# Transposing the softmax weights of both attention passes by transfers on ScalarE's queue instead of on TensorE

## The chip, the cores and the metric

The kernel runs on the 8 cores of one Trainium2 chip. Every core computes one of the 8 sequences of the batch by itself; the cores exchange nothing. The time is that of the slowest core, in microseconds of the device. On each core five engines run their own instruction streams and meet at semaphores: TensorE (PE, matrix products), VectorE (DVE), ScalarE (ACT), GpSimd (POOL) and SyncE (SP), which issues transfers. All transfers run on 16 DMA engines of the core, whichever engine has issued them.

## The reference

The model has two layers over 4096 tokens of width 1024. Each layer has a mixing part (gated MLP and convolution in the first, a state-space layer in the second), then cross-attention into 256 memory tokens with 4 heads, then a SwiGLU feed-forward part. The change touches only the attention:

```python
def cross_attention(xn, memn, wq, wk, wv, wo):
    q = (xn @ wq).reshape(bn, s, CA_HEADS, CA_HEAD_DIM)
    k = (memn @ wk).reshape(bn, m, CA_HEADS, CA_HEAD_DIM)
    v = (memn @ wv).reshape(bn, m, CA_HEADS, CA_HEAD_DIM)
    sc = jnp.einsum('bshd,bmhd->bhsm', q, k).astype(jnp.float32) * (CA_HEAD_DIM ** -0.5)
    p = jax.nn.softmax(sc, axis=-1).astype(v.dtype)
    o = jnp.einsum('bhsm,bmhd->bshd', p, v).reshape(bn, s, D_MODEL)
    return o @ wo
```

## The kernel before

**Stages.** The 4096 tokens are cut into `NT` = 8 blocks of 512. The kernel goes over all blocks in passes: the first layer's mixing part ("L0"), the first attention pass ("C0", `li` = 0, about 583 to 875 us), the first feed-forward part ("F0"), the state-space layer ("L1"), the second attention pass ("C1", `li` = 1, about 2043 to 2340 us) and the second feed-forward part ("F1"). Between passes the activations `x` (features on the partitions, tokens along the free axis) go out to device memory and come back, by transfers on SP's queue; weights come by POOL's queue.

**Attention, folded.** Keys and values have been multiplied with their projections beforehand, so a block `u` needs two large products: the scores of each head, `xn` times `cm` (64 matmuls of 128x512, `pe_scores`), and the output, `cpt` times `cvw` (64 matmuls of 128x512 in 8 groups `("cvo", li, u, dc)`, `pe_cross`).

**Between the two products.** The scores come out with 128 tokens on the partitions and 4 heads x 256 memory tokens along the free axis, for each of four token groups `b`. DVE takes the maxima (`dve_max`), ACT the exponentials into `ce` (`act_exp`), DVE divides by the sum and writes the weights `cp` in bf16 (`dve_weights`; `cp0a` and `cp0b` are the first pass's buffers for `b` = 0, 1 and 2, 3, `cp1a` and `cp1b` the second's). The output product contracts over the memory tokens, so the weights have to be transposed first: `pe_turn` does 8 transposes of 128x128 per group into PSUM (L937) and `act_turn` copies the 128x1024 result into `cpt` (L1331). A block has 32 transposes and 4 copies; there are 16 blocks in all.

**Order.** Each engine's order is written out by hand. For block `u`, PE does (`pe_ahead`, then `pe_cross`): the 32 transposes of `u`, the scores of `u + 1`, four sums of squares for the norm of block `u + 2` (L703), two groups of the output product, four more sums, six groups of the output product. ACT does the four copies of `u`, then the exponentials of `u + 1` for the groups 0 to 2, four squares of `u + 2`, the exponentials of group 3, four squares and the factor `rstd` of the norm. DVE does the softmax of `u + 1`, then adds the output of `u` to the residual `x` (L1452), with the norm of `u + 2` (L1443, writes `xn`) in the middle. There are exceptions at the ends: block 0 of each pass is transposed ahead of its product with the preceding pass's last output product in between, and in the last block (`u` = 7) no scores of a next block stand between the transposes and the product that needs them.

**What holds what.** `cpt` has a single buffer for the four groups, so it can be overwritten only when the product of block `u - 1` has ended. `cp` also has a single buffer for each group: `dve_weights` of block `u + 1` waits until group `b` of block `u` has been read. PE's product waits once for the last of the four copies, `A["ev", "t", li, u, 3]`. Semaphores of compute engines count instructions; a transfer raises its own semaphore by 16 when it has landed.

Of the kernel before, what the change touches and what calls it, by code (L numbers as in the profile page):

```python
# [7 lines left out]
BF16 = mybir.dt.bfloat16  # L8
AF = mybir.ActivationFunctionType
# [6 lines left out]
NT = SEQ // T  # L16
# [87 lines left out]
class Kernel:  # L104
# [8 lines left out]
    def build(self):  # L113
# [16 lines left out]
        with self.st as st:  # L130
# [135 lines left out]
            self.kab_out = self.sig("kab_out")  # L266
            self.cm_in = self.sig("cm_in")
            self.cvw_in = self.sig("cvw_in")
            self.gu_in = [self.sig("gu_in%d" % k) for k in range(11)]
            self.dn_in = [self.sig("dn_in%d" % k) for k in range(4)]  # L270
            self.l1_in = {k: self.sig("l1_%s_in" % k) for k in ("wi", "w1", "rot", "w2", "kab", "wo")}
# [655 lines left out]
            self.group(pe, ("s", li, u, b, half), "a", lambda dc: self.xn[:, dc, b * 128:(b + 1) * 128],  # L927
                       lambda dc: cm[:, 2 * half:2 * half + 2, dc, :], 8, first=first)

    def pe_turn(self, pe, li, u, b):  # L930

        P, V = self.P, self.V
        cp = self.ca[li][3][b // 2]
        pb = self.open(pe, ("t", li, u, b), "a").bitcast(BF16)
        pe.wait_ge(V.s, V["p", li, u, b])
        for hm in range(8):
            i = pe.transpose(pb[:, hm * 128:(hm + 1) * 128], cp[:, b % 2, hm * 128:(hm + 1) * 128], self.ident_bf[:])  # L937
        i.then_inc(P.up(("t", li, u, b)))

    def cross_next(self, li, u):  # L940

        if u + 2 < NT:
            return ("C%d" % li, u + 2)
        return ("F%d" % li, 0) if u == (6 if li == 0 else 7) else None

    def pe_ahead(self, pe, li, u):

        for b in range(4):
            self.pe_turn(pe, li, u, b)
        if u + 1 < NT:  # L950
            for b in range(4):
                self.pe_scores(pe, li, u + 1, b)

    def pe_cross(self, pe, li, u):
        P, A = self.P, self.A
        cvw, cpt = self.ca[li][1], self.ca[li][4]
        if u > 0:
            self.pe_ahead(pe, li, u)
        nxt = self.cross_next(li, u) if (li, u) != (1, 0) else None
        late = u + 1 == NT or (li, u) == (0, 0)  # L960
        if nxt is not None and not late:
            self.pe_sums(pe, nxt, range(0, 4))
        if u == 0:
            pe.wait_ge(self.cvw_in.s, self.cvw_in[li])
        pe.wait_ge(A.s, A["ev", "t", li, u, 3])
        for dc in range(8):
            if nxt is not None and not late and dc == 2:
                self.pe_sums(pe, nxt, range(4, 8))
            self.group(pe, ("cvo", li, u, dc), "v", lambda hm: cvw[:, hm, dc * 128:(dc + 1) * 128], lambda hm: cpt[:, hm, :], 8)
        if nxt is not None and late:  # L970
            self.pe_sums(pe, nxt, range(8))
        if li == 0:
            self.pe_states(pe, u)
# [345 lines left out]
                             accum_out=self.cst[:, 1, b % 2, k:k + 1]).then_inc(A.up(("ev", "s", li, u, b, half)))  # L1319

    def act_turn(self, a, li, u, b):
        P, A = self.P, self.A
        cpt = self.ca[li][4]
        a.wait_ge(P.s, P["t", li, u, b])
        if (li, u, b) == (0, 0, 0):
            a.wait_ge(self.V.s, self.V["ga", NT - 1, 3])
        elif (li, u, b) == (1, 0, 0):
            a.wait_ge(P.s, P["y", NT - 1, 3])
        elif u > 0 and b == 0:
            a.wait_ge(P.s, P["cvo", li, u - 1, 7])  # L1330
        a.activation(cpt[:, :, b * 128:(b + 1) * 128], self.bank_of(("t", li, u, b)).bitcast(BF16).rearrange("p (h n) -> p h n", h=8),  # L1331
                     AF.Copy).then_inc(A.up(("ev", "t", li, u, b)))

    def act_cross(self, a, li, u):
        if (li, u) == (1, 0):
# [461 lines left out]
    def dve_weights(self, v, li, u, b):  # L1797
        P, V, A = self.P, self.V, self.A
        ce, cp = self.ca[li][2], self.ca[li][3][b // 2]
        v.wait_ge(A.s, A["ev", "s", li, u, b, 1])  # L1800
        self.chain(v, v.reciprocal(self.cst[:, 2, b % 2, :], self.cst[:, 1, b % 2, :]))
        if u > 0:
            v.wait_ge(P.s, P["t", li, u - 1, b])
        for k in range(4):
            v.tensor_scalar(cp[:, b % 2, k * 256:(k + 1) * 256], ce[:, b % 2, k * 256:(k + 1) * 256], self.cst[:, 2, b % 2, k:k + 1], None,  # L1805
                            ALU.mult).then_inc(V.up(("p", li, u, b)))
# [253 lines left out]
```

## Time and profile before

| | |
|---|---|
| time, median of 3 runs | 3283.64 us (3281.16 to 3525.7) |
| profiled execution: its time, and the span of its slowest core | 3281.64 us, 3280.0 us |
| spans of the 8 cores | 3258.1 to 3280.0 us |
| mean granted clock of TensorE | 0.980 to 0.984 of 2.4 GHz |
| PE busy | 3122.4 us, 95% of the span |
| DVE, ACT, POOL busy | 1389.0, 1155.1, 415.2 us |
| the 512 transposes of both passes, one of them | 219 ns (median) |
| the 64 copies into `cpt` | 60.4 us of ACT, 1035 ns each |

A matmul's duration counts from its start to its end, and matmuls overlap: 64 matmuls of 379 ns each take 13.98 us, not 24. So stretches of PE are read by start times. The page's second part shows the span in 40 slices of 82 us; the two attention passes are slices 8 to 11 and 26 to 29:

```profile
PE   6799998899999999999999897899999999999998
DVE  7644444788322223223223986566322223223222
ACT  4465555454313213222321333555213122222311
DMA  8577776533971021201114667585701001101100
```

A digit is a busy share in tenths (9 is 90% or more); the DMA row is the mean over the 16 DMA engines. Times in the rows below are microseconds from the start of the span on the slowest core unless they say ns.

### The profile page before, as it was taken

The numbers are of one execution on the slowest core, as the hardware profiler recorded it, in microseconds if no ns is written. First come the engines' busy times: TensorE is split into PE (matmuls) and PEld (weight loads), VectorE is DVE, ScalarE is ACT, GpSimd is POOL, SyncE is SP. The second block draws the span as 40 slices with busy tenths as digits, with TensorE's granted clock in tenths as the row PEclk, the third lists the DMA queues.
The fourth block names the chain that finished last, engine by engine and source line by source line (L and its number), as shares of the span: only waits on it lengthen the run. The fifth ranks groups of instructions, "written<-read, shape, count | busy, mean of one in ns | idle before, by whom it ended". The sixth has DMA issues, their size and how long they took to land.

```text
span 3280.0 us, 49450 instructions; the slowest of 8 cores (3258.1 to 3280.0 us)
## 1 busy us (share of the span) xinstructions
PE 3122.4 (95%) x17213; PEld 1515.9 (46%) x17213; DVE 1389.0 (42%) x2373; ACT 1155.1 (35%) x2257; POOL 415.2 (13%) x429
## 2 busy tenths in 40 slices
PE   6799998899999999999999897899999999999998
PEld 3455565344444444444444554344444444444443
DVE  7644444788322223223223986566322223223222
ACT  4465555454313213222321333555213122222311
POOL 2111110100112012111210110000001011100100
PEclk9899999999999999999999998999999999999999
DMA  8577776533971021201114667585701001101100
GB/s 181 145 173 168 179 194 199 148 120 134 222 131 52 26 65 39 65 26 52 52 42 154 149 140 174 99 217 167 188 12 52 32 21 52 52 1 52 52 26 26
DMA packets 115167, 334.32 MB, mean 102 GB/s; under 512 B 33856, under 2 KB 46400, under 8 KB 107760
## 3 DMA queue, kind: packets, MB, share of 16 engines
q1 hardware_dynamic: 93456, 228.53, 21.6%
q0 software_dynamic: 21472, 102.64, 17.3%
q8 instruction: 146, 2.39, 0.3%
q14 instruction: 93, 0.76, 0.1%
HBM read 250.59 MB, written 125.63 MB: 115 GB/s over the span
## 4 chain that ended last, share of the span: by engine, by line
PE 81%; DVE 7%; DMA 4%; ACT 3%; issue 3%; SPq 2%; POOL 0%; DVEq 0%; ACTq 0%; POOLq 0%
PE ps L730 75%; SPq L319 2%; PE ps L878 2%; DMA scr_w<-w1rb 1%; ACT sq L1105 1%; DMA gy<-gys 1%; DVE xn L1443 1%; PE ps L787 1%; PE ps L703 1%; DMA l_wi<-l_w_in 1%; PE ps L937 1%; DVE cst L1794 1%; DVE cp0a L1805 0%; PE ps L804 0%; DVE rotp L1580 0%
## 5 line engine op out<-in xcount | busy, mean ns | idle before, releaser
L730 PE MATMUL ps<-xn,wgu 128*128 128x512 bf16 x5632 | 1227.1, 380 | 8.1 <-DMA wgu<-ffn_gu 5.0
L730 PEld LDWEIGHTS ps<-xn,wgu 128*128 128x128 bf16 x5632 | 551.6, 98 | 677.6 <-issue 16.0
L1842 DVE TENSOR_TENSOR hid<-scr,ps 128x512 bf16<-128x512 f32 x352 | 241.9, 687 | 915.5 <-PE ps L730 601.1
L730 PE MATMUL ps<-hid,wdn 128*128 128x512 bf16 x2816 | 610.7, 379 | 0.0
L1363 ACT ACTIVATE scr<-ps 128x512 f32<-128x512 f32 x352 | 210.2, 597 | 1041.9 <-PE ps L730 1041.5
L730 PEld LDWEIGHTS ps<-hid,wdn 128*128 128x128 bf16 x2816 | 275.4, 98 | 331.8
L1452 DVE TENSOR_TENSOR xB<-xB,ps 128x512 f32<-128x512 f32 x168 | 113.5, 686 | 367.5 <-PE ps L730 365.5
L730 PE MATMUL ps<-cm,xn 128*128 128x512 bf16 x1024 | 231.0, 383 | 8.6 <-DVE xn L1443 5.4
L730 PE MATMUL ps<-cpt,cvw 128*128 128x512 bf16 x1024 | 229.3, 383 | 7.5 <-ACT cpt L1331 7.5
L730 PE MATMUL ps<-xn,l_wi 128*128 128x512 bf16 x832 | 189.5, 387 | 21.3 <-DVE scr L1786 13.5
L722 POOL TENSOR_TENSOR rstd<-sq 128x512 f32<-128x512 bf16 x29 | 33.4, 1152 | 1190.6 <-ACT sq L1105 1157.3
L722 POOL TENSOR_TENSOR rstd<-rstd,sq 128x512 f32<-128x512 f32 x145 | 167.3, 1154 | 123.5 <-ACT sq L1105 115.5
L1452 DVE TENSOR_TENSOR xA<-xA,ps 128x512 f32<-128x512 f32 x104 | 70.3, 686 | 231.2 <-PE ps L730 230.8
L730 PEld LDWEIGHTS ps<-cm,xn 128*128 128x128 bf16 x1024 | 100.2, 99 | 132.2 <-issue 19.7
L730 PEld LDWEIGHTS ps<-cpt,cvw 128*128 128x128 bf16 x1024 | 100.1, 99 | 130.5 <-issue 14.4
L1105 ACT ACTIVATE sq<-xA 128x512 bf16<-128x512 f32 x232 | 130.2, 622 | 68.8 <-PE ps L703 40.5
L1318 ACT ACTIVATE ce<-ps,cst 128x256 f32<-128x256 f32 x256 | 118.5, 473 | 84.4 <-DVE cst L1794 68.0
L1363 ACT ACT_TABLE_LOAD x30 | 38.5, 1283 | 286.6 <-PE ps L730 284.2
L730 PEld LDWEIGHTS ps<-xn,l_wi 128*128 128x128 bf16 x832 | 82.9, 100 | 119.8 <-issue 29.9
L730 PE MATMUL ps<-gy,l_wo 128*128 128x512 bf16 x512 | 120.6, 397 | 13.6 <-DMA gy<-gys 6.4
L703 PE MATMUL ps<-sq,ones_bf 128*128 128x512 bf16 x216 | 74.3, 402 | 58.3 <-ACT sq L1105 41.8
L1443 DVE SCALAR_TENSOR_TENSOR xn<-xA,gv,rstd 128x512 bf16<-128x512 f32 x168 | 113.1, 746 | 21.8 <-ACT rstd L1123 21.6
(270 smaller groups left out, 2853.0 us busy)
## 6 DMA issues: line engine op xcount, KB each, us to landing
scr_res<-xB SPq DMA_DIRECT2D x68, 512.0 KB, 5.9
xA<-scr_res SPq DMA_DIRECT2D x52, 512.0 KB, 6.9
xB<-scr_res SPq DMA_DIRECT2D x52, 512.0 KB, 7.1
wgu<-ffn_gu POOLq DMA_DIRECT2D x22, 1024.0 KB, 15.1
scr_res<-xA SPq DMA_DIRECT2D x36, 512.0 KB, 2.8
xA<-x SPq DMA_DIRECT2D x32, 512.0 KB, 12.9
xB<-x SPq DMA_DIRECT2D x32, 512.0 KB, 10.2
scr_res<-xC POOLq DMA_DIRECT2D x32, 512.0 KB, 7.7
```

What stands on the lines that cost most here:

```text
L319: sp.dma_start(out=dst[32 * j:32 * j + 32, ph], in_=src[32 * ph:32 * ph + 32, 4 * j:4 * j + 4, :]).then_inc(sg.up(key, 16), 16)
L703: pe.matmul(pb, self.ones_bf[:], self.sq[:, dc % 4, :], start=dc == 0, stop=dc == 7).then_inc(P.up(("sqr",) + key + (dc,)))
L722: g.tensor_tensor(o, self.sq[:, 0, :] if dc == 1 else acc, self.sq[:, dc % 4, :], ALU.add).then_inc(G.up(("pre",) + key + (dc,)))
L730: i = pe.matmul(pb, lhs(k), rhs(k), start=k == 0, stop=k == n - 1)
L787: k = pe.matmul(pb[:, j * 256:j * 256 + 256], self.fp[:, dc, j * 128:j * 128 + 128], self.memn[n // 8][:, dc, :], start=dc == 0, stop=dc == 7)
L878: n = pe.matmul(pb[:, j * 128:(j + 1) * 128], self.conv[:, b, m].rearrange("p s c -> p (s c)"), hs[:, b, 32 - 4 * m:160 - 4 * m], start=m ...
L1105: a.activation(self.sq[:, dc % 4, :], self.x[s][:, dc, :], AF.Square).then_inc(A.up(("sq",) + key + (dc,)))
L1318: a.activation(ce[:, b % 2, k * 256:(k + 1) * 256], pb[:, h * 256:(h + 1) * 256], AF.Exp, bias=self.cst[:, 0, b % 2, k:k + 1], accum_out=s ...
L1363: a.activation(self.scr[:, hc % 2, :], self.bank_of(("ga", li, u, hc)), AF.Silu).then_inc(A.up(("ev", "ga", li, u, hc)))
L1443: v.scalar_tensor_tensor(self.xn[:, dc, :], self.x[s][:, dc, :], self.gv[:, gc + dc:gc + dc + 1], self.rstd[:], ALU.mult, ALU.mult).then_i ...
L1452: v.tensor_tensor(x, x, self.bank_of(key), ALU.add).then_inc(V.up(("x", ps, i, dc)))
L1842: v.tensor_tensor(self.hid[:, hc, :], self.scr[:, hc % 2, :], self.bank_of(("up", li, u, hc)), ALU.mult).then_inc(V.up(("hid", li, u, hc)))
```

## The change

PE no longer transposes: `pe_turn` is gone and `pe_ahead` begins with the scores of the next block. `act_turn` no longer copies from PSUM. In its place ACT issues, for each group `b`, one transfer that transposes the 128x1024 weights in `cp` into `cpt` (128 partitions x 8 x 128). It waits for the weights on DVE's semaphore, which PE did before, and for the end of the output product of block `u - 1`, as before. Each group has a semaphore `cpt_in[b]`. PE waits for all four ahead of the output product, and DVE waits for the one of its group before it overwrites `cp`. The order of everything else is the same, and 64 PSUM banks fewer are taken in turn.

```diff
--- before.py
+++ after.py
@@ -266,6 +266,7 @@
             self.kab_out = self.sig("kab_out")
             self.cm_in = self.sig("cm_in")
             self.cvw_in = self.sig("cvw_in")
+            self.cpt_in = [self.sig("cpt_in%d" % b) for b in range(4)]
             self.gu_in = [self.sig("gu_in%d" % k) for k in range(11)]
@@ -927,16 +928,6 @@
-    def pe_turn(self, pe, li, u, b):
-
-        P, V = self.P, self.V
-        cp = self.ca[li][3][b // 2]
-        pb = self.open(pe, ("t", li, u, b), "a").bitcast(BF16)
-        pe.wait_ge(V.s, V["p", li, u, b])
-        for hm in range(8):
-            i = pe.transpose(pb[:, hm * 128:(hm + 1) * 128], cp[:, b % 2, hm * 128:(hm + 1) * 128], self.ident_bf[:])
-        i.then_inc(P.up(("t", li, u, b)))
-
@@ -945,8 +936,6 @@
     def pe_ahead(self, pe, li, u):
 
-        for b in range(4):
-            self.pe_turn(pe, li, u, b)
         if u + 1 < NT:
@@ -962,7 +951,8 @@
-        pe.wait_ge(A.s, A["ev", "t", li, u, 3])
+        for b in range(4):
+            pe.wait_ge(self.cpt_in[b].s, self.cpt_in[b][li, u])
         for dc in range(8):
@@ -1319,17 +1309,16 @@
     def act_turn(self, a, li, u, b):
-        P, A = self.P, self.A
-        cpt = self.ca[li][4]
-        a.wait_ge(P.s, P["t", li, u, b])
+        P, V = self.P, self.V
+        cp, cpt = self.ca[li][3][b // 2], self.ca[li][4]
+        a.wait_ge(V.s, V["p", li, u, b])
         if (li, u, b) == (0, 0, 0):
-            a.wait_ge(self.V.s, self.V["ga", NT - 1, 3])
+            a.wait_ge(V.s, V["ga", NT - 1, 3])
         elif (li, u, b) == (1, 0, 0):
             a.wait_ge(P.s, P["y", NT - 1, 3])
         elif u > 0 and b == 0:
             a.wait_ge(P.s, P["cvo", li, u - 1, 7])
-        a.activation(cpt[:, :, b * 128:(b + 1) * 128], self.bank_of(("t", li, u, b)).bitcast(BF16).rearrange("p (h n) -> p h n", h=8),
-                     AF.Copy).then_inc(A.up(("ev", "t", li, u, b)))
+        a.dma_start_transpose(out=cpt[:, :, b * 128:(b + 1) * 128], in_=cp[:, b % 2, :]).then_inc(self.cpt_in[b].up((li, u), 16), 16)
@@ -1800,7 +1789,7 @@
         if u > 0:
-            v.wait_ge(P.s, P["t", li, u - 1, b])
+            v.wait_ge(self.cpt_in[b].s, self.cpt_in[b][li, u - 1])
         for k in range(4):
```

PE's order in the second pass, from the end of one block's output product (`cpt` with `cvw`) to the start of the next, before:

```order
L730 MATMUL ps<-cpt_91,cvw_87 128x512 x48
L937 MATMUL ps<-ident_bf,cp1a 128x128 x16
L937 MATMUL ps<-ident_bf,cp1b 128x128 x16
L730 MATMUL ps<-cm_86,xn 128x512 x64
L703 MATMUL ps<-sq,ones_bf 128x512 x4
L730 MATMUL ps<-cpt_91,cvw_87 128x512 x16
```

and with the change:

```order
L731 MATMUL ps<-cpt_91,cvw_87 128x512 x48
L731 MATMUL ps<-cm_86,xn 128x512 x64
L704 MATMUL ps<-sq,ones_bf 128x512 x4
L731 MATMUL ps<-cpt_91,cvw_87 128x512 x16
L704 MATMUL ps<-sq,ones_bf 128x512 x4
```

The two rows of transposes are gone and the scores (`cm` with `xn`) follow the product directly. ACT's order in the same block, from the norm factor to the first squares, before:

```order
L1123 ACTIVATE rstd<-rstd 128x512
L1331 ACTIVATE cpt_91<-ps 128x8x128 x4
L1318 ACTIVATE ce_88,cst<-ps,cst 128x256 x12
L1105 ACTIVATE sq<-xD 128x512 x4
L1318 ACTIVATE ce_88,cst<-ps,cst 128x256 x4
```

and with the change:

```order
L1113 ACTIVATE rstd<-rstd 128x512
L1321 DMA_TRANSPOSE cpt_91<-cp1a 128x8x128 x2
L1321 DMA_TRANSPOSE cpt_91<-cp1b 128x8x128 x2
L1308 ACTIVATE ce_88,cst<-ps,cst 128x256 x12
L1095 ACTIVATE sq<-xD 128x512 x4
L1308 ACTIVATE ce_88,cst<-ps,cst 128x256 x4
```

The four copies have become four issues of transfers at the same place; the exponentials of the next block (`ce`) and the squares (`sq`) stand behind them as before.

## Rows read from the trace of the kernel before

**Rows 1.** Page: the chain that ended last, by engine.
```profile
PE 81%; DVE 7%; DMA 4%; ACT 3%; issue 3%; SPq 2%; POOL 0%; DVEq 0%; ACTq 0%; POOLq 0%
```

**Rows 2.** Windows: the two attention passes (columns in the first line).
```profile
core 5: us, PE busy (x) PEld busy (x) DVE busy (x) ACT busy (x) POOL busy (x), PEclk, DMA share, GB/s
622.00:875.00 253.00, 235.78 (x1309) 111.83 (x1308) 185.02 (x327) 118.53 (x296) 30.32 (x29) 0.97 0.56 161
2060.00:2340.00 280.00, 268.43 (x1391) 125.61 (x1390) 165.88 (x349) 139.69 (x358) 12.90 (x19) 0.98 0.69 170
```

**Rows 3.** Timeline of PE, second pass, block 2: start us, us, what, count, [idle before].
```profile
2165.31 1.06 PE L937 MATMUL ps<-ident_bf,cp1a 128*128 128x128 bf16 x16
...
2167.10 13.98 PE L730 MATMUL ps<-cm,xn 128*128 128x512 bf16 x64
2180.91 1.49 PE L703 MATMUL ps<-sq,ones_bf 128*128 128x512 bf16 x4
2182.25 2.97 PE L730 MATMUL ps<-cpt,cvw 128*128 128x512 bf16 x13
```

**Rows 4.** Waits of PE, whole run: us in total, times, longest us.
```profile
PE ps L730 <- ACT cpt L1331: 7.5, 2, 4.7
```

**Rows 5.** Timeline of PE, transposes and first scores of the other blocks: [idle before <- releaser].
```profile
589.34 1.01 PE L937 MATMUL ps<-ident_bf,cp0b 128*128 128x128 bf16 x8 [4.72 <-DVE cp0b L1805]
...
594.93 0.38 PE L730 MATMUL ps<-cm,xn 128*128 128x512 bf16 x1 [0.28 <-DVE xn L1443]
...
642.00 0.38 PE L730 MATMUL ps<-cm,xn 128*128 128x512 bf16 x1 [0.83 <-DVE xn L1443]
...
2081.92 0.38 PE L730 MATMUL ps<-cm,xn 128*128 128x512 bf16 x1 [0.56 <-DVE xn L1443]
```

**Rows 6.** Timeline of PE, last block of each pass; start of the first feed-forward.
```profile
851.65 1.06 PE L937 MATMUL ps<-ident_bf,cp0a 128*128 128x128 bf16 x16
...
858.26 16.67 PE L730 MATMUL ps<-cpt,cvw 128*128 128x512 bf16 x64 [4.66 <-ACT cpt L1331]
...
907.53 50.47 PE L730 MATMUL ps<-xn,wgu 128*128 128x512 bf16 x224 [4.97 <-DMA wgu<-ffn_gu]
...
2321.27 1.06 PE L937 MATMUL ps<-ident_bf,cp1a 128*128 128x128 bf16 x16
...
2326.05 13.97 PE L730 MATMUL ps<-cpt,cvw 128*128 128x512 bf16 x64 [2.83 <-ACT cpt L1331]
```

**Rows 7.** Windows around the first pass's last wait (columns as in Rows 2).
```profile
851.60:858.30 6.70, 2.04 (x37) 1.90 (x35) 0.01 (x1) 6.41 (x7) 5.91 (x10) 0.90 0.92 196
858.30:862.00 3.70, 3.70 (x9) 1.25 (x10) 0.06 (x1) 0.00 (x0) 0.88 (x2) 0.50 0.96 162
```

**Rows 8.** Timeline of ACT, second pass, block 2.
```profile
2166.07 3.77 ACT L1331 ACTIVATE cpt<-ps 128x1024 bf16<-128x1024 bf16 x4 [9.40 <-PE ps L937]
...
2169.88 0.47 ACT L1318 ACTIVATE ce<-ps,cst 128x256 f32<-128x256 f32 x1
...
2179.70 2.18 ACT L1105 ACTIVATE sq<-xB 128x512 bf16<-128x512 f32 x4
```

**Rows 9.** Timeline of DVE, second pass, block 2.
```profile
2173.50 1.14 DVE L1805 TENSOR_SCALAR cp1a<-ce,cst 128x256 bf16<-128x256 f32 x4 [0.17 <-DVE cst L1801]
```

**Rows 10.** Windows, second pass, the 5 us after a `cvo` product (columns as in Rows 2).
```profile
2133.00:2138.00 5.00, 5.00 (x49) 3.24 (x47) 2.71 (x5) 3.92 (x5) 0.00 (x0) 1.00 1.04 254
```

**Rows 11.** Timeline of SP's queue: issues in second pass, in first pass, of 16 small transfers.
```profile
2135.57 10.54 SPq L299 DMA_DIRECT2D xA<-scr_res  x4
...
751.32 3.38 SPq L299 DMA_DIRECT2D xB<-scr_res  x4
...
525.04 10.13 SPq L313 DMA_DIRECT2D hsh<-hb  x16
```

**Rows 12.** DMA issues, median us to landing: whole run; second row only 830 to 860 us.
```profile
hsh<-hb SPq DMA_DIRECT2D x128, 32.0 KB, 2.3
...
xB<-scr_res SPq DMA_DIRECT2D x4, 512.0 KB, 24.6
```

## The prediction

> **What bounds the kernel now.** I read the chain of waits first: TensorE (PE) holds 81% of what ended last [rows 1], so a microsecond taken from PE counts unless something else becomes late. Then the two attention passes, the only stages touched: DVE is busy 185 of 253 us and ACT 119 in the first, 166 and 140 of 280 in the second, and the 16 DMA engines are busy 56% and 69% of the time [rows 2]. DMA is no idle resource there. Third, PE in one block of 512 tokens [rows 3]: 32 transposes from 2165.31 to 2167.10 (1.79 us), 64 score matmuls for the next block (13.8 us), four sums, and the product with `cpt` from 2182.25. From the end of one `cvo` product to the start of the next PE has 16.94 us. Of the waits on the old path, PE lost 7.5 us to the copies into `cpt` [rows 4] and 4.7 us to late weights `cp0b` [rows 5].
>
> **How the new path runs.** ACT issues four transfers of 128x1024 bf16 (256 KB, 1 MB a block) once `cvo` of the previous block has ended, because `cpt` has one buffer. PE does scores and sums meanwhile, and needs all four before its next product. So the time to hide them in is 16.94 - 1.79 = 15.15 us. Call x the time from the end of `cvo` to the last of the four landings; all depends on it.
>
> **x, bounded.** No transposing transfer is in the trace. Near side: the DMA engines moved 254 GB/s at a share of 1.04 [rows 10], which puts 1 MB at 4.1 us, and a 32 KB SBUF-to-SBUF transfer lands in 2.3 us [rows 12]: x = 6.4 us as an estimate. Far side: sixteen such transfers (512 KB in 256-byte pieces) took SP 10.13 us to issue [rows 11]; 1 MB at that pace is 20.3 us, with landing 22.6 us. As these engines are full just when the transfers start [rows 10], I double the moving part for sharing with SP's and POOL's queues: 2.3 + 8.2 = 10.5 us, and take x near 10 to 12 us in the steady blocks. That is nearer the near end because a 256 KB transfer is issued whole, not in 32 KB pieces, and below 15.15 us, so hidden.
>
> The Trainium skill's page "VectorE: DVE Perf Modes", section "The three transpose paths", speaks against the change: it lists 1309 ns for a 128x128 bf16 block through the DMA crossbar against 390 ns on TensorE, and its rules prefer TensorE where the result may land in PSUM. One after another the 32 blocks of a step would give an estimate of x = 41.9 us by that figure. No run here shows that figure yet.
>
> **The sum,** against the profiled execution's own 3281.64 us.
> - Steady blocks: blocks 2 to 6 of the first pass and 1 to 6 of the second, 11 in all, lose 1.79 us each [rows 3]: -19.7.
> - Blocks 0 and 1 of the first pass and block 0 of the second: PE's next scores already wait for `xn` behind the transposes (0.28, 0.83, 0.56 us, the first of several such waits each [rows 5]). Remove the transposes and PE waits for the same `xn` longer: 0. That takes the 4.7 us wait for `cp0b` too, because the norm for those scores stands behind these weights on DVE.
> - Last block of each pass: no scores are left to hide the transfers. Before, 858.26 - 851.65 = 6.6 us and 2326.05 - 2321.27 = 4.8 us from transposes to product [rows 6]. The second: x = 7 us with the loads over, +2.2, and since a wait of 4.66 us was followed by a granted clock of 0.50, the level of 1.2 GHz [rows 7], and the product then took 16.67 instead of 13.97 us [rows 6], +2.7. In the first DMA is congested (a load issued there lands in 24.6 us [rows 12], share 0.92 [rows 7]); I take x = 12, +5.4, of which 5.0 is taken back since PE waits 4.97 us for `wgu` at 907.53 anyway [rows 6]: +0.4. Together +5.3.
> - In block 0 PE then has one unbroken idle stretch where it had that wait between transposes [rows 5], which lowers the clock somewhat: +1 (between 0 and the 2.7 above).
> - ACT: four copies end 4.5 us after `cvo` (2166.07 + 3.77 against 2165.31 [rows 8]); four issues replace them. SP's plain issues of four loads took 3.38 us in the first pass, 10.54 us when the queues were full [rows 11]. Behind them wait the exponentials of the next scores, first at 2169.88, that is 4.6 us after `cvo`, and behind these the squares at 2179.70, for which PE's sums wait [rows 8]. The scores start at 2167.10, so with them right behind `cvo` the first exponential is due after 2.8 us; I take 3.4 us of issuing, the rest made up in ACT's short waits: 0. The copies themselves gave no time on the path apart from the 7.5 us of [rows 4], which lie in the last blocks and are counted there.
> - DVE writes the new weights over the old at 2173.50, 8.2 us after `cvo` [rows 9], 6.4 us once the transposes are gone, and now waits for the first transfer to have landed. The first quarter of x is about 2.3 + 2 us: 0. If it is late, the second half of the maxima for the next 128 tokens is queued behind it, and through them the exponentials.
> - Loads and stores share their engines with 16 MB more in all. SP loads a block's activations three blocks ahead in the code (`u + 3`), against a landing that even at its worst was 24.6 us [rows 12]: 0; without that cover the squares and PE's sums would be late.
>
> Sum: -19.7 + 5.3 + 1 = -13.4, so 3268.2 us for a profiled execution. The median shown, 3283.64 us, is 2.0 us above the profiled one; that makes 3270.2, and I write 3271. If all 16 blocks lost 1.79 us and the 7.5 and 4.7 us of waits went too, the gain would be 28.6 + 12.2 = 41 us, 1.3%. Faster by 2% (66 us) is out of reach of the mechanism; 2% is about what a measurement of this kernel can tell from no change.
>
> **Rivals.**
> 1. *x beyond the cover: slower.* Each steady block then costs x - 16.94 instead of -1.79 and the two last cost x each: 11 (x - 16.94) + 2x - 11.4 - 5.0 = 13x - 203. A wait of 2.83 us left the product at 13.97 us and one of 4.66 us made it 16.67 [rows 6], so from about 4 us on each steady block pays 2.7 more: 13x - 173. That is over +66 as soon as the waits reach 4 us, x = 19.2, which is 4.8 us a transfer. With the far bound, x = 22.6: +121, 3405 us. For it: full DMA engines [rows 10], and the pace of small pieces [rows 11]. Against: few and large instructions.
>  By the skill's 1309 ns, x = 41.9, the same formula gives an estimate of +372 us, about 3655.
> 2. *Late, but within 2%.* Either x is 16 to 19 us (13x - 203: +5 to +44), or ACT is held by its issues as SP was, 10.5 us: the squares, 9.8 us behind the first exponential [rows 8], come 20.3 us after `cvo`, when PE's sums are due at 13.8. That is 6.5 us of waiting, or about 3 if ACT makes up for its short waits in between; in 11 blocks +33 to +72, against -19.7: +13 to +52. About 3315. This is also the case in which the change does not free ACT as it says.
> 3. *More than the sum*: the waits go too and nothing comes in their place, 3283.6 - 41 = 3242.
>
> **Chances.** Forecast 0.49 (its own range 3256 to 3284); rival 1 0.25; rival 2 0.24; rival 3 0.02, still within 2%. So faster 0.01, same 0.74, slower 0.25. Range: 3255, the forecast with its exposed waits at nothing, to 3405, the far bound; left out are rival 3 and what rival 1 has beyond that bound, some 0.15.
>
> **What would show it.** Right: no transposes on PE and scores directly behind `cvo`; `cpt` landing before the sums end, gap from `cvo` to `cvo` near 15.2 us; first exponential within 3 us of the scores' start; waits of PE for DMA `cpt` only in the two last blocks, 7 and 12 us. Wrong: PE waiting for `cpt` in every block with the clock at 0.5 after it (rival 1); ACT idle between issues and late exponentials, PE waiting for `sq` (rival 2); DVE waiting for DMA before `cp`. The forecast falls with one number: x above 15 us.

## The result

The changed kernel is slower: a median of 3573.14 us over 4 runs (3524.04 to 3621.4) against 3283.71 us for the kernel before, run beside it on the same chip. The ratio is 1.0754, with a 95% interval of 1.0706 to 1.0802, or some 3531 us where the kernel before takes 3284. Some executions of most kernels here, two of these four among them, take longer on one die at a lower granted clock; every ratio in this document is formed without those. The forecast was 3271 us, its range ended at 3405. The profiled execution took 3524.04 us, 3522.2 on its slowest core; all eight cores ran at a granted clock of 0.942 to 0.948 (0.980 to 0.984 before).

The page of the changed kernel: busy time and instructions of each engine, the new queue (packets, MB, share of 16 engines), and the chain that ended last, which answers to [rows 1].

```profile
PE 3122.4 (89%) x16701; PEld 1492.1 (42%) x16701; DVE 1390.9 (39%) x2373; ACT 1092.4 (31%) x2193; POOL 415.7 (12%) x429
...
q10 hardware_dynamic: 67584, 16.79, 5.0%
...
PE 73%; ACTq 8%; DVE 8%; issue 3%; ACT 3%; DMA 2%; SPq 2%; DVEq 0%; POOLq 0%
```

Two things stand out. The ACT queue's issues, nothing before, hold 8% of the chain. And PE is busy for 3122.4 us, as long as before, with 512 instructions fewer: what the transposes freed, 28.6 us by the forecast's count, went into matmuls at the lower clock.

The waits (line waited at, releaser: us in total, times, longest), of PE and of ACT; the last row is from ACT's answer. They answer to [rows 4] and to the `xn` waits of [rows 5].

```profile
PE ps L704 <- ACT sq L1095: 188.4, 32, 23.1
PE ps L731 <- DMA cpt<-cp0b: 73.6, 1, 73.6
PE ps L731 <- DVE xn L1432: 24.0, 10, 8.4
...
PE ps L731 <- DMA cpt<-cp1b: 17.8, 1, 17.8
...
PE ps L731 <- ACT ce L1308: 12.7, 3, 10.2
...
ACT ce L1308 <- issue: 212.3, 8, 36.2
```

Before, the sums of squares waited 41.8 us for `sq`, and the other kinds 8.0 (`xn`), 7.5 (`cpt`) and 1.3 us (`ce`). So: squares +146.6, `cpt` +83.9 (91.4 less 7.5), `xn` +16.0, `ce` +11.4, together 258 us, against a span 242 us longer. The rest is smaller waits that shrank. The largest item was to be 0 in the forecast. The other seven cores show the same: 181 to 205 us for squares, 52.4 to 91.9 us for `cpt` in the last block of the first pass and 17.7 to 21.8 in that of the second.

One steady block (blocks 2 to 6 of the first pass and 1 to 6 of the second are meant by that), second pass: PE, then ACT's and SP's queues and ACT (start, us, [idle before <- releaser]). It answers to [rows 3] and [rows 8].

```profile
2330.78 10.52 PE L731 MATMUL ps<-cpt,cvw 128*128 128x512 bf16 x48
2341.14 13.98 PE L731 MATMUL ps<-cm,xn 128*128 128x512 bf16 x64
2366.43 2.14 PE L704 MATMUL ps<-sq,ones_bf 128*128 128x512 bf16 x4 [11.32 <-ACT sq L1095]
...
2341.38 4.62 ACTq L1321 DMA_TRANSPOSE cpt<-cp1a  x2
...
2343.43 7.08 SPq L300 DMA_DIRECT2D xB<-scr_res  x4
2346.08 11.03 ACTq L1321 DMA_TRANSPOSE cpt<-cp1b  x2
2357.21 0.47 ACT L1308 ACTIVATE ce<-ps,cst 128x256 f32<-128x256 f32 x1 [24.71 <-issue]
...
2365.66 0.62 ACT L1095 ACTIVATE sq<-xB 128x512 bf16<-128x512 f32 x1
```

The scores do follow `cvo` directly. But the four issues take from 2341.38 to 2357.11, and the first exponential runs 16.1 us after the scores' start, where before it ran 2.8 us after it [rows 3, 8]. The squares start 24.5 us after the scores' start instead of 12.6, and PE waits 11.32 us for them. The second pair of issues, beside SP's four loads, took 11.03 us; the first 4.62.

The duration of one issue by group (ns, minimum/median/maximum), and the quiet case in block 0 of the first pass, with its landing times (median us).

```profile
L1321 ACTq DMA_TRANSPOSE cpt<-cp0a x16: 1248/1486/25350, 589.0 to 932.1; - x16
L1321 ACTq DMA_TRANSPOSE cpt<-cp0b x16: 1286/3640/40229, 592.5 to 978.3; - x16
...
588.24 17.88 PE L731 MATMUL ps<-cm,xn 128*128 128x512 bf16 x64 [8.38 <-DVE xn L1432]
...
592.46 1.31 ACTq L1321 DMA_TRANSPOSE cpt<-cp0b  x1
...
cpt<-cp0a ACTq DMA_TRANSPOSE x2, 3.3
cpt<-cp0b ACTq DMA_TRANSPOSE x2, 3.7
```

With the queues nearly empty an issue costs 1.3 us (the first of these four took 2.0) and the transfer lands in 3.3 to 3.7 us. So neither explains 8 to 30 us by itself. But the four issues together took 6.2 us even here, from 589.01 to 595.17, more than the 3.4 us of the forecast.

The last block of the first pass, and the window of its wait (columns as in [rows 2]); it answers to [rows 6, 7].

```profile
930.69 1.07 POOL L677 DMA_DIRECT2D wgu<-ffn_gu  x2 [26.91 <-PE ps L831]
931.74 5.20 POOL L568 DMA_DIRECT2D scr_kab<-scr_kt  x8
...
938.01 61.33 ACTq L1321 DMA_TRANSPOSE cpt<-cp0b  x2
...
1003.71 6.56 PE L731 MATMUL ps<-cpt,cvw 128*128 128x512 bf16 x21 [73.59 <-DMA cpt<-cp0b]
...
930.00:1003.00 73.00, 0.11 (x2) 0.00 (x0) 0.00 (x0) 2.64 (x3) 7.89 (x13) 0.52 1.12 156
```

POOL starts feed-forward weights and eight copies into `scr_kab` as the transfers go out, and SP four loads of `xB` and a store to `scr_w`; two issues take 61.33 us, PE stands still, the DMA engines are full (1.12) and the clock is 0.52.

### The profile page after: what moved, and what is told of

Its sections match the earlier page's. It is cut to its first block, busy times and chain, and to the rows that moved or that the text cites. A ratio compares the mean times of both kernels' runs of the same rounds, so it can differ in the third digit from the quotient of the medians.

```text
span 3522.2 us, 48346 instructions; the slowest of 8 cores (3480.2 to 3522.2 us)
## 1 busy us (share of the span) xinstructions
PE 3122.4 (89%) x16701; PEld 1492.1 (42%) x16701; DVE 1390.9 (39%) x2373; ACT 1092.4 (31%) x2193; POOL 415.7 (12%) x429
## 4 chain that ended last, share of the span: by engine, by line
PE 73%; ACTq 8%; DVE 8%; issue 3%; ACT 3%; DMA 2%; SPq 2%; DVEq 0%; POOLq 0%
PE ps L731 68%; ACTq L1321 8%; SPq L320 2%; PE ps L879 1%; PE ps L704 1%; ACT ce L1308 1%; DVE xn L1432 1%; DMA gy<-gys 1%; DMA cpt<-cp0b 1%; DVE cst L1783 1%; PE ps L788 1%; ACT sq L1095 1%; SPq L314 1%; DVE cp0a L1794 0%; DVE cp1a L1794 0%
## 5 line engine op out<-in xcount | busy, mean ns | idle before, releaser
L731 PE MATMUL ps<-cpt,cvw 128*128 128x512 bf16 x1024 | 245.8, 403 | 92.0 <-DMA cpt<-cp0b 73.6
L704 PE MATMUL ps<-sq,ones_bf 128*128 128x512 bf16 x216 | 81.5, 443 | 201.8 <-ACT sq L1095 188.4
L704 PEld LDWEIGHTS ps<-sq,ones_bf 128*128 128x128 bf16 x216 | 21.4, 99 | 259.3 <-issue 249.1
```

Source lines behind the costliest of these rows:

```text
L704: pe.matmul(pb, self.ones_bf[:], self.sq[:, dc % 4, :], start=dc == 0, stop=dc == 7).then_inc(P.up(("sqr",) + key + (dc,)))
L731: i = pe.matmul(pb, lhs(k), rhs(k), start=k == 0, stop=k == n - 1)
```

## The experiments

All ratios are against the kernel before, run on the same chip. Each expectation defines its own theories A, B and so on. The first question is whether ACT is held by its issues because other traffic fills the queues, or whether transposing by transfer is slow by itself.

| Run | what it is | ratio, 95% interval |
|---|---|---|
| changed kernel | | 1.0754 [1.0706, 1.0802] |
| none | only block 0 of each pass is transposed | 1.0013 [0.9994, 1.0032] |
| plain_copy | plain transfers, same bytes, same place | 1.039 [1.0336, 1.0445] |
| quiet | some of the other traffic held back | 1.0291 [1.0221, 1.036] |
| half | half the bytes per transfer | 1.0468 [1.039, 1.0546] |
| copy3 | before, each copy of ACT three times | 1.0352 [1.031, 1.0395] |
| sp_issue | blocks 1 to 7 issued by SP | none, too few executions |
| sp_mid | steady blocks issued by SP, the others as before | 1.0088 [1.0063, 1.0113] |
| last_pe | last blocks as before | 1.0529 [1.0456, 1.0602] |
| only_last | only last blocks changed | 1.0271 [1.0232, 1.031] |
| only_last_gate | the same, POOL's last loads gated | 1.007 [1.0045, 1.0095] |
| before_sq | before, short squares | 0.9967 [0.9944, 0.999] |
| none_sq | none, short squares | 0.9982 [0.996, 1.0005] |

**Nothing in the transposes' place (none).** Blocks 1 to 7 of each pass are not transposed at all; their output products read block 0's weights. PE and DVE wait for block 0's transfers instead (not shown).

```diff
     def act_turn(self, a, li, u, b):
+        if u > 0:
+            return
```

> Leaves out every transposing transfer except those of block 0 of each pass (the later products read block 0's weights), so it shows what the removal of PE's transposes is worth when nothing takes their place. Theory A (the sum's gain was right, the loss is all in the transfers): 11 steady blocks lose 1.8 us each, the two last blocks lose 6.6 and 4.8 us of waiting, of which up to 5 come back at the wait for wgu: -20 to -31 us, a ratio to the kernel before of 0.990 to 0.994. Rival B (without its transposes PE is held by something else anyway, DVE or xn): ratio 0.998 to 1.003.

Ratio 1.0013, rival B's: no gain is there to be had. Five block periods of each pass, start to start of `cvo`, in the kernel before and then in this run (columns as in [rows 2]):

```profile
662.43:835.19 172.76, 164.15 (x937) 78.86 (x937) 138.27 (x248) 90.53 (x238) 13.99 (x12) 0.99 0.41 140
2150.64:2307.46 156.82, 156.25 (x837) 74.81 (x838) 101.83 (x217) 83.92 (x227) 4.89 (x9) 1.00 0.70 179
...
665.94:836.13 170.19, 157.96 (x776) 70.20 (x777) 138.84 (x248) 71.94 (x218) 14.04 (x12) 0.96 0.38 129
2152.77:2307.77 155.00, 150.90 (x678) 66.42 (x678) 101.94 (x217) 66.05 (x207) 4.91 (x9) 0.98 0.72 177
```

Five transposed blocks should give 5 x 1.79 = 9.0 us per pass. PE's busy time fell by 6.2 and 5.4 us, since the clock also fell (0.99 to 0.96, 1.00 to 0.98), and the periods by 2.6 and 1.8; idle time took the rest. The idle time is before the sums of squares: 1.99, 6.20, 1.64 us in three blocks of the first pass, where before it was 0.21, 4.40, 0.20. So something else sets when the squares are ready. In the first pass it is DVE. The block whose `cvo` ends at 677.11 us in the kernel before (its first transposes start there) and at 680.61 us in this run (the scores start there): DVE's first maxima and PE's sums, before and then in this run.

```profile
682.03 1.29 DVE L1794 TENSOR_REDUCE cst<-ps 128x2 f32<-128x512 f32 x2 [0.52 <-DVE tabA L1562]
693.08 1.93 PE L703 MATMUL ps<-sq,ones_bf 128*128 128x512 bf16 x4 [0.21 <-ACT sq L1105]
...
685.53 1.29 DVE L1785 TENSOR_REDUCE cst<-ps 128x2 f32<-128x512 f32 x2 [0.52 <-DVE tabA L1553]
696.58 2.14 PE L704 MATMUL ps<-sq,ones_bf 128*128 128x512 bf16 x4 [1.99 <-ACT sq L1095]
```

Both times the maxima start 4.92 us after the end of `cvo`, directly behind DVE's last additions to `x` and its work on the state-space tables (`zt`, `tabA`), and the sums 15.97 us after it. The earlier scores bring nothing; PE is only ready 1.79 us sooner. In the second pass, where DVE has no such tables, the first maximum follows the scores' start by 2.0 us in both kernels, so there the chain does move forward with the scores. But it ends only just in time: PE waits 0.28 to 2.98 us in four of five blocks, and short waits bring the clock down with them.

Over the whole first pass, from its first scores (568.03) to its last product's end (866.40), 9 us were gained, most of them in the last block, which no longer waits for transposes and copies. The wait for `wgu` behind it grew from 4.97 us [rows 6] to 15.94:

```profile
910.13 51.03 PE L731 MATMUL ps<-xn,wgu 128*128 128x512 bf16 x224 [15.94 <-DMA wgu<-ffn_gu]
```

Over the second pass, up to the next feed-forward's first product, 5.9 us were gained. Of these two executions the one without transposes ends 3.7 us sooner (spans 3276.3 and 3280.0 us); the interval of the ratio leaves room for 2 us.

**The hold of ACT without any transfer (copy3).** The kernel before, each copy done three times, one after the other (the waits between them are not shown), so that ACT is held where the issues stand.

```diff
+        for n in range(3):
             a.activation(cpt[:, :, b * 128:(b + 1) * 128], ..., AF.Copy)...
```

> The kernel before with each of ACT's copies into cpt done three times, no transfer involved: ACT is held about 9.5 us longer ahead of the exponentials in each block. In the changed kernel PE's wait for sq was the hold minus 4.5 us. If lateness of ACT alone makes such waits (theory A), each of the 11 steady blocks waits 6 to 8 us for sq here and the two last blocks 9 us more for cpt: ratio 1.025 to 1.045. Rival (ACT has slack, and the waits for sq in the changed kernel were late activations, slowed loads by SP): ratio 1.00 to 1.012.

Ratio 1.0352. Timeline of ACT and PE, first pass:

```profile
697.69 12.69 ACT L1334 ACTIVATE cpt<-ps 128x1024 bf16<-128x1024 bf16 x12 [9.40 <-PE ps L937]
710.28 0.47 ACT L1318 ACTIVATE ce<-ps,cst 128x256 f32<-128x256 f32 x1
...
720.68 1.62 PE L703 MATMUL ps<-sq,ones_bf 128*128 128x512 bf16 x3 [7.98 <-ACT sq L1105]
```

In the same block of the changed kernel ACT's four issues ended at 709.49, 12.8 us after the end of `cvo`, and PE waited 8.79 us. Held by copies instead, to 13.4 us after it, with not one transfer, PE waits 7.98 us, and 7.3 to 8.0 us in ten of the eleven steady blocks. It is the time that ACT is held that counts, not what holds it.

**Less to transpose (half).** Each transfer takes 4 of the 8 blocks of 128 columns, that is two of the four heads; the other half of `cpt` isn't written, and the output product reads the first half twice (that line is not shown).

```diff
-        a.dma_start_transpose(out=cpt[:, :, b * 128:(b + 1) * 128], in_=cp[:, b % 2, :])...
+        a.dma_start_transpose(out=cpt[:, 0:4, b * 128:(b + 1) * 128], in_=cp[:, b % 2, 0:512])...
```

> The changed kernel with transfers of half the size (two of four heads are transposed, 128x512, and the output product reads them twice). If the hold of ACT goes by the data that move ahead of it and in it (theory A): issues in a quiet queue 0.6 to 0.7 us instead of 1.3, the hold of a steady block falls to about half, from 13 to 28 us to 7 to 15, waits for sq from 8 to 23 us to 4 to 11; ratio 1.03 to 1.05. Rival (a fixed price per issue, or other traffic alone): ratio 1.065 to 1.075.

Ratio 1.0468. In the block just read, the issues took 3.36 and 3.78 us instead of 3.82 and 8.62, and the wait for squares was 3.49 us instead of 8.79. The wait for `cpt` in the first pass's last block hardly changed, 70.5 us: that one doesn't go by bytes of this queue. Nor does the price in a quiet moment: an issue took 1.19 us at the least, against 1.25, where 0.6 to 0.7 had been expected.

**The same bytes, not transposed (plain_copy).** Ordinary transfers of `cp` into `cpt`, so the product gets weights that are not transposed.

```diff
-        a.dma_start_transpose(out=cpt[:, :, b * 128:(b + 1) * 128], in_=cp[:, b % 2, :])...
+        a.dma_start(out=cpt[:, :, b * 128:(b + 1) * 128], in_=cp[:, b % 2, :].rearrange("p (h n) -> p h n", h=8))...
```

> ACT issues ordinary copies of the same bytes (256 KB from cp to cpt, without transposing, so the output product gets untransposed weights) in place of the transposing transfers, at the same places. Theory C (the crossbar's way of moving, small pieces and a sequencer that is held while they move, is what suffers from other traffic): an issue takes about 0.6 us, as SP's plain issues do, PE's waits for sq stay near the kernel before, ratio 0.99 to 1.01. Rival A' (any 1 MB burst on ACT's queue is held while SP's loads fill the engines): issues of 2 to 4 us each, ratio 1.03 to 1.08.

Ratio 1.039, within rival A' and outside theory C: about half of the loss is there for any transfer issued at this place, and the other half comes with the transposing. Its queue on the page, the durations of its issues, and PE's waits:

```profile
q10 hardware_dynamic: 66560, 16.78, 2.3%
...
L1321 ACTq DMA_DIRECT2D cpt<-cp0b x16: 657/1894/42034, 588.9 to 903.2; - x16
...
PE ps L704 <- ACT sq L1095: 114.1, 34, 22.3
PE ps L731 <- DMA cpt<-cp0b: 64.2, 3, 60.3
```

The same bytes take 2.3% of the 16 engines' time against 5.0%, and an issue of `cp0b` 0.66 us at least against 1.29. But the longest issue is still 42 us.

**The queues emptier (quiet).** SP's loads for a later block wait until the next block's transfers have landed, and POOL's last loads of feed-forward weights in the first pass wait for the transfers of block 7. SP's stores and POOL's other loads stay where they were.

> The changed kernel, but SP's loads of the next activations wait until the four transfers of the following block have landed, and POOL's last loads of wgu in the first pass wait for the transfers of block 7. Theory A (other transfers on the same DMA engines hold ACT's issues): the four issues of a steady block end 6 to 8 us after cvo instead of 13 to 28, PE's wait for sq falls from 8 to 23 us a block to 2 to 4, the wait of 73.6 us in block 7 falls below 15; ratio 1.00 to 1.02. Rival B (a transposing transfer is slow by itself): issues as long as before, ratio 1.06 to 1.08.

Ratio 1.0291, below rival B's but above theory A's 1.00 to 1.02. The profiled execution had a granted clock of 0.90 on its slowest core, so of it only issue times and waits for transfers are read. In the steady blocks the four issues took 7.3 to 10.3 us, against 7.9 to 26.7 in the changed kernel, and the last blocks' waits for `cpt` were 9.6 and 10.9 us. At the start of each pass, beside loads that the edit doesn't hold back (three of `wgu` by POOL, those of `gy` and `xD` by SP), two issues still took 21.8 and 20.1 us. More than half of the loss (0.0754 to 0.0291) thus came from other queues' traffic. Since plain_copy's half and this one overlap, they can't be added: the transposing costs most where the queues are full.

**SP issues instead (sp_issue, sp_mid).** Transfers of blocks 1 to 7 stand in SP's program, ahead of its last store and the loads; block 0 stays with ACT.

> The same transposing transfers for blocks 1 to 7, issued on SP's queue ahead of its last store and its loads instead of on ACT's; ACT issues only block 0's. Theory A (ACT held by its issues, exponentials and squares late, is the loss in the steady blocks): PE's waits for sq return to under 3 us a block; if anything PE waits 0 to 6 us for cpt; ratio 1.00 to 1.04, the two last blocks being most of it. Rival D (the data themselves land too late, and ACT's hold only hides it): PE waits 8 to 15 us a block for cpt, ratio 1.05 to 1.08.

Its executions are too scattered for a ratio (3381.2 to 3694.03 us). In the trace (slowest core, granted clock 0.931) PE's waits for squares were 1.99 and 6.35 us in the two blocks after block 1 of the first pass, close to those of the run without transposes, but up to 7.9 us in the others, where under 3 us had been expected; the last blocks waited 58.4 and 13.3 us for `cpt`. The next run keeps the two apart: steady blocks by SP, the others by PE and ACT as before.

> Transposing transfers on SP's queue ahead of its last store and loads for blocks 2 to 6 of the first and 1 to 6 of the second pass; the other blocks by PE and ACT as before. The transfers do the same work as in the changed kernel for the 11 steady blocks, with ACT free and the two exposed blocks gone. Theory A: PE waits for sq 0 to 6 us a block, as in the kernel that leaves the transfers out; ratio 0.996 to 1.008. Rival D (the transfers cost the steady blocks by their data traffic too): ratio above 1.02.

Ratio 1.0088, just above the range expected. Timeline of one of its blocks, second pass:

```profile
2251.40 12.07 SPq L1359 DMA_TRANSPOSE cpt<-cp1a  x2
2264.93 1.14 DVE L1834 TENSOR_SCALAR cp1a<-ce,cst 128x256 bf16<-128x256 f32 x4 [8.41 <-DMA cpt<-cp1a]
2266.77 0.47 ACT L1330 ACTIVATE ce<-ps,cst 128x256 f32<-128x256 f32 x1 [9.21 <-DVE cst L1821]
...
2267.28 3.46 SPq L300 DMA_DIRECT2D xA<-scr_res  x4
2273.59 2.40 ACT L1117 ACTIVATE sq<-xA 128x512 bf16<-128x512 f32 x4 [2.49 <-DMA xA<-scr_res]
2274.36 2.36 PE L707 MATMUL ps<-sq,ones_bf 128*128 128x512 bf16 x4 [10.08 <-ACT sq L1117]
```

ACT is free, but the late transfer now shows in two other places. DVE may overwrite `cp` only when it has landed: it waits 8.41 us, its next maxima stand behind that, and ACT's exponentials wait 9.21 us for them. This is the term that the prediction described and set to 0, and it is most of PE's 10.08 us. And SP is held by its issues: the load of `xA` goes out 17 us after the end of `cvo`, where before it was 2.3 us (2135.57 [rows 11] against 2133.28), which adds another 2.49 us ahead of the squares. In all PE waited 72.5 us for squares (41.8 before), and 10.7 for `wgu` instead of 5.0. Neither ACT's nor SP's queue was a free place for these issues.

**The last blocks, from both sides (last_pe, only_last, only_last_gate).** First with block 7 of each pass done as before and the rest changed; then with nothing but block 7 changed; then that with POOL's last loads, and its copies into `scr_kab`, behind the first pass's last transfers.

> The changed kernel, but block 7 of each pass is transposed by PE and copied by ACT as before; blocks 0 to 6 keep the transfers. Theory A (two losses that add: ACT held in the steady blocks, and exposed landings in the two last blocks): the waits of 73.6 and 17.8 us for cpt go, replaced by about 5 and 3 us, some 80 us or 2.4% less than the changed kernel: ratio 1.045 to 1.058. Rival (the long wait of block 7 was only time in which the next stage's weights land, so it comes back as a wait for wgu): ratio above 1.065.

> Transfers on ACT's queue for block 7 of each pass only; blocks 0 to 6 by TensorE with ACT's copies as before. Theory A (the changed kernel's cost adds up block by block, and the last blocks lose because the transfers meet POOL's loads of the feed-forward weights): the waits of 73.6 and 17.8 us return in place of 4.7 and 2.8, so +60 to +90 us, 1.018 to 1.028 of before. It answers to the run without the last blocks' transfers, 1.0529, since 1.0754 less 1.0529 is 0.0225. Theory B (the queue is slow because the transfers of seven blocks stand before it, or because the whole pass has drifted late against POOL's loads): waits under 30 us together, below 1.008.

> As the run before, and POOL starts its last loads of the feed-forward weights (blocks 0 to 5 of wgu, before the pass ends) only when the first pass's last four transfers have landed. Theory A: the long transfer of the first pass falls to about 10 us, as it did where SP's loads were gated too (9.6 us), but PE then waits longer for the first weights (5 to 15 us more). +15 to +35 us, 1.005 to 1.011 of before, and 10 to 20 thousandths below the kernel without the gate. If POOL's loads are not what holds them: no difference between the two.

Ratios 1.0529, 1.0271 and 1.007, all in the ranges expected. The first two parts add up to 0.080, the changed kernel has 0.0754. With nothing but block 7 changed, the long waits return without seven blocks of transfers ahead of them: 50.0 to 96.1 us on cores 4 to 7, which ran at a granted clock of 0.967 to 0.972, and 18.4 to 20.7 us in the second pass. PE's waits with the gate:

```profile
PE ps L733 <- DMA cpt<-cp0b: 32.9, 1, 32.9
PE ps L733 <- DMA cpt<-cp1b: 19.7, 1, 19.7
```

Holding POOL's transfers back takes 20 of the 27 thousandths away. Even so 32.9 us remain on this core and 19.5 to 23.3 on the others, beside SP's loads and `scr_w`, where 10 had been expected. The second pass, which the gate doesn't touch, is as it was.

**Where the gain would be (before_sq, none_sq).** Squares over 64 of 512 columns in both passes (the rest of `sq` keeps old values), in the kernel before and in the one without transposes.

```diff
+            w = 64 if ps in ("C0", "C1") else 512
-            a.activation(self.sq[:, dc % 4, :], self.x[s][:, dc, :], AF.Square)...
+            a.activation(self.sq[:, dc % 4, 0:w], self.x[s][:, dc, 0:w], AF.Square)...
```

> The kernel before, with each square of the two attention passes (the line that fills sq for the next block's norm) taken over 64 of its 512 columns; the rest of sq keeps what was there. A control for the next run. On ACT each of the eight squares of a block costs less (0.54 us now, perhaps 0.25), and the last four, behind which PE's sums wait, end about 1.2 us sooner. Before's waits of PE for the squares in steady blocks are 0.2 to 1.1 us, once 4.4: they shrink. Theory A (the softmax chain on DVE and ACT, squares at its end, sets when a block's sums can start) and theory B (the time the transposes leave is lost elsewhere): both expect 0.997 to 1.000 against before.

> The same short squares in the kernel that makes transfers for block 0 of each pass alone and transposes nothing after that. Its earlier run with whole squares was 1.0013 of before, and PE waited 1.6 to 6.2 us for squares where before waited 0.2 to 4.4. Theory A: with the chain's end 1.2 us sooner, a good part of the 1.79 us of transposes becomes gain; 11 steady blocks give 10 to 15 us, of which the first pass's part (some 6 us) goes into the wait for the feed-forward weights. So 2 to 5 thousandths below the control, 0.993 to 0.997 of before, with the waits for squares at most 1 us longer than in the control. Theory B: no more than 1 thousandth from the control.

Theory A's number failed: 0.9967 and 0.9982, where 2 to 5 thousandths less than the control had been expected. The intervals overlap, so no difference is shown. The same five periods as above, control first:

```profile
659.16:827.74 168.58, 162.73 (x937) 79.31 (x936) 139.45 (x252) 77.83 (x239) 13.98 (x12) 0.98 0.48 142
2152.98:2315.15 162.17, 157.93 (x838) 75.61 (x837) 101.97 (x217) 71.55 (x228) 4.77 (x9) 0.98 0.68 171
...
663.14:827.30 164.16, 154.38 (x778) 70.25 (x778) 140.02 (x252) 59.30 (x220) 14.04 (x12) 0.98 0.42 143
2160.34:2313.21 152.87, 149.84 (x678) 66.70 (x676) 101.98 (x217) 52.44 (x207) 4.87 (x9) 0.98 0.72 182
```

In these two executions the steady periods lose 4.4 and 9.3 us, against 2.6 and 1.8 with whole squares, which speaks for the chain (though the control's second period holds a wait of 4.01 us that none_sq's doesn't). But outside them the time was given back: the wait for `wgu` was 16.6 us against 9.9, and at the start of the second pass PE waited 7.35 and 1.37 us for PSUM banks that the exponentials `ce` still had to read. That the chain which ends in the squares sets the pace of a steady block is supported by these traces, not shown by the times. That a gain there doesn't reach the end of the kernel is what both pairs show, within their intervals of some 2 thousandths either way.

## Why the prediction was wrong

**ACT's issues, the step that failed first.** The sum had "I take 3.4 us of issuing ... 0". In the steady blocks the fourth issue ended 8 to 30 us after `cvo`. The prediction had a row of 10.54 us for four issues on SP [rows 11] and chose the other, 3.38 us, although the DMA engines are full just then [rows 10]; even in a quiet moment the four took 6.2 us. The price, over the blocks of both passes, was 11 waits of 8.31 to 23.14 us for squares, 158 us together. Before, these blocks waited some 7. One of the 11, the 8.31 us, is only in part ACT's: DVE was held for 4.5 us there in a single instruction, as it was for 4.3 us in the kernel before, for a reason that no row shows. Rival 2 had this mechanism and its signature exactly (ACT idle between issues, late exponentials, PE waiting for `sq`), but at 3 to 6 us a block, since it ended the hold at 10.5 us. The loss, some 247 us, was beyond even the far bound of rival 1 (+121), but came by rival 2's way. Block 1 of the first pass, priced at 0, has one of the longest waits, 21.49 us, and in block 0 of the second ACT's four issues lasted from 2218.30 to 2245.62, behind which PE waited 10.2 us for banks that `ce` had to read.

**x.** PE never waited for `cpt` in a steady block, so x was never on the path there. That doesn't mean that the 15.15 us of scores and sums covered the transfers: in the block at 697 us the last two landed a median of 14.9 us after their issues, which began 4.2 us after `cvo`, so x was at least 19 us. The wait for squares simply lasted longer. What x alone would have cost stays open; in last_pe, block 6 of the second pass, which has no squares ahead of its product, waited 8.2 us for `cpt` on the slowest core. The Trainium skill's page "VectorE: DVE Perf Modes", section "The three transpose paths", has 1309 ns a 128x128 block; if its blocks went one after another, a transfer of 8 would take an estimate of 10.5 us by it. The quiet rows have 3.3 to 3.7 us from issue to landing, so here the measurement decides against adding it up, as the prediction did for 41.9 us; under load a landing took up to 64.6 us, which no price of one transfer gives.

**The last blocks.** Forecast x = 12 and 7 us, together +5.3. The waits alone were 73.59 and 17.77 us. The sum looked at SP's and POOL's load up to 860 us and at a landing of 24.6 us [rows 12], but took the time of a transfer, not that of an issue that waits for room; the 7 us in the second pass failed as well. The runs last_pe and only_last put this part at 0.0225 to 0.0271, 74 to 89 us.

**Steady blocks, -19.7.** This gain was not there even with nothing in place of the transposes (1.0013). That PE holds 81% of the chain [rows 1] was read as if a microsecond of PE were a microsecond of time. In the first pass the sums can start 16 us after `cvo`, set by DVE's work, and the transposes stood where PE waits now; in the second the chain ends just when PE needs it; and behind the first pass stands the wait for `wgu`. Rival 3 falls with it. What the prediction said of the last block (5.0 us "is taken back since PE waits 4.97 us for `wgu`") holds for everything gained in the first pass.

**The clock.** Forecast +1, in one place. There it was right: in block 0 the scores took 17.88 us after an idle stretch of 8.38, against 16.95 before (591.77 to 608.72), +0.9. What it left out are the waits of every other block. From 719.40 to 723 us, behind the wait of 8.79 us, the granted clock was 0.50, the level of 1.2 GHz, and the first 16 matmuls of the product took 4.89 us instead of 3.61. Over the kernel the lower clock took back all that the transposes had freed: PE is busy for 3122.4 us in both.

**Right steps.** Blocks 0 and 1 brought no gain, though not the 0 of the sum either. The `xn` wait in block 0 took the place of the `cp0b` wait. DVE's and SP's own terms stayed small in the changed kernel, where ACT's hold came first; with ACT free they were not (sp_mid). What was named as showing rival 2 was what the trace showed.

## What to carry to other kernels

An engine that issues a transfer is held until the queue takes it, and everything behind it in its program is held too; for four transposing transfers a block that was 6.2 us in a quiet moment, 8 to 27 us in the steady blocks, and 61 us for two of them where the DMA engines were fullest. Price such an edit by the issue time in the busiest row of the same stretch, times what stands behind it, before asking when the data lands. And before counting what an engine on the chain gives up, look at what it waits for next, and what sets that: here DVE's work, the chain behind it and the next stage's weights left nothing of it that could be measured.

## What the runs showed of the hardware

- A quiet DMA transpose of 128x1024 bf16 holds the issuing queue 1.25 to 1.3 us and lands in 3.3 to 3.7 us; one of half the bytes 1.19 us, a plain transfer of the same bytes from 0.60 us on. All 64 take 5.0% of the 16 engines' time in the changed kernel, 2.3% in plain_copy.
- An issue took up to 40.2 us (61.33 us for two) while POOL's and SP's transfers were in flight, 42.0 us for a plain one. The Trainium skill's page "DMA: Bandwidth & Descriptors", section "Issuing engines are not separate DMA queues", says that transfers of all issuing engines run on the same 16 engines and interleave, which these rows bear out. It also calls the time to initiate usually small relative to the transfer; here, in the block at 697 us, two issues of 8.62 us together went with landings a median of 14.9 us after them.
- The DMA engines showed a busy share of 1.12 while moving only 156 GB/s, in the last block of the changed kernel, against 254 GB/s at 1.04 in [rows 10].
